# Loading the dense expert rows of a PEER layer in pairs of chunks

### What does this kernel compute?

```python
def tok_fn(args):
    xc, ec, gc = args
    act = jax.nn.gelu(jnp.einsum('td,tkd->tk', xc, u[ec]), approximate=False)
    return jnp.einsum('tk,tkd->td', gc * act, v[ec])      # v: 16384 x 2048

return lax.map(tok_fn, (xs, es, gs)).reshape(b, s, d)
...
h = h + peer_ffn(rmsnorm(h, ln_ffn[i]), peer_wq[i], peer_keys[i], peer_u[i], peer_v[i])
```

### Which lines change?

Two chunks are loaded by one DMA into one of two pair buffers, which lie where the four buffers lay; `vraw` are their halves. In DRAM the dense columns are laid out by the host so that each partition's rows of both chunks lie side by side, 11008 B. A pair's load waits once, until the low products of the chunk that lay in the second half of its buffer are done. There are two semaphores for landing instead of four, and ScalarE waits once a pair. The engines' arithmetic is the same.

```diff
-    vraw = [at(f"vraw{r}", 176 * KB + 4 * VDENSE * r, [P, VDENSE]) for r in range(VRING)]
+    vpair = [at(f"vpair{b}", 176 * KB + 8 * VDENSE * b, [P, 2 * VDENSE]) for b in range(VRING // 2)]
+    vraw = [vpair[r // 2][:, r % 2 * VDENSE:(r % 2 + 1) * VDENSE] for r in range(VRING)]
...
-    v_landed = [sem(f"v_landed{r}") for r in range(VRING)]
+    v_landed = [sem(f"v_pair_landed{b}") for b in range(VRING // 2)]
...
-            vview = v_dense.rearrange("(c q) d -> q c d", q=P)
-
-            def v_load(c, r):
-
-                sp.dma_start(vraw[r % VRING][:, :], vview[:, bass.ds(c, 1), :]
-                             .rearrange("q o d -> q (o d)")).then_inc(v_landed[r % VRING], 16)
-
-            for c in range(VBODY):
+            def v_load(n, b):
+
+                sp.dma_start(vpair[b][:, :], v_dense[bass.ds(n, 1), :, :].rearrange("o q d -> q (o d)"))\
+                    .then_inc(v_landed[b], 16)
+
+            for c in range(0, VBODY, 2):
                 if c >= VRING:
-                    sp.wait_ge(v_lo_mm, c - VRING + 1)
-                v_load(c, c)
-                if c == VRING - 1:
+                    sp.wait_ge(v_lo_mm, c + 2 - VRING)
+                v_load(c // 2, c // 2 % 2)
+                if c == VRING - 2:
                     sp.wait_ge(pp_sb, 8 + TT)
...
             with sp.Fori(1, V_TURNS) as i:
-                for r in range(VBODY):
-                    sp.wait_ge(v_lo_mm, VBODY * i + r - VRING + 1)
-                    v_load(VBODY * i + r, r)
+                for c in range(0, VBODY, 2):
+                    sp.wait_ge(v_lo_mm, VBODY * i + c + 2 - VRING)
+                    v_load(VBODY // 2 * i + c // 2, c // 2 % 2)
...
-                act.wait_ge(v_landed[r % VRING], 16 * (VBODY // VRING * i + r // VRING + 1))
+                if r % 2 == 0:
+                    act.wait_ge(v_landed[r // 2 % 2], 16 * (VBODY // VRING * i + r // VRING + 1))
...
+    v_pairs = v[:, VGATH:].reshape(NKEYS // 2, 2, P, VDENSE).transpose(0, 2, 1, 3).reshape(NKEYS // 2, P, 2 * VDENSE)
...
-                    ("peer_v_gathered", v[:, :VGATH]), ("peer_v_dense", v[:, VGATH:])):
+                    ("peer_v_gathered", v[:, :VGATH]), ("peer_v_dense", v_pairs)):
```

### What did one profiled run look like?

One profiled execution on the slowest core, in us unless ns is written; L12 is line 12 of the kernel. 1 busy time (PEld: TensorE's weight loads), 2 busy tenths in 40 slices (PEclk: granted clock), 3 DMA queues, 4 the chain that ended last, 5 costly groups with the idle time before them and its releaser, 6 DMA issues. The chain is left out here.

```text
span 1853.0 us, 23414 instructions
## 1 busy us (share of the span) xinstructions
PE 1309.9 (71%) x7393; PEld 1173.8 (63%) x7393; DVE 1456.0 (79%) x1960; ACT 788.5 (43%) x1348; POOL 830.4 (45%) x838
## 2 busy tenths in 40 slices
PE   7999999999995543000111112389999999999897
PEld 6999999988974431000111111277899999988786
DVE  5334555574368878999999999998999999989855
ACT  4323445554210013000565566864444444444554
POOL 1100000000054434555555555378888888888303
PEclk9999999999997776555555555589999999999998
DMA  7974444457599999999999999928999999999952
GB/s 243 295 220 136 137 137 136 138 204 228 179 366 411 411 406 363 368 403 394 412 407 414 405 414 406 415 100 313 381 364 372 377 368 373 371 341 370 340 187 109
DMA packets 172276, 575.04 MB, mean 310 GB/s; under 512 B 14805, under 2 KB 88870, under 8 KB 138289
## 3 DMA queue, kind: packets, MB, share of 16 engines
q0 software_dynamic: 58544, 362.96, 49.2%
q1 hardware_dynamic: 113664, 211.20, 33.2%
HBM read 569.89 MB, written 7.36 MB: 312 GB/s over the span
## 5 line engine op out<-in xcount | busy, mean ns | idle before, releaser
L1494 DVE SCALAR_TENSOR_TENSOR rows<-rows,banks 128x2048 f32<-128x2048 f32 x232 | 520.1, 2280 | 30.7 <-DMA rows<-peer_u_dram,expert 30.7
L742 POOL DMA_INDIRECT vrow<-peer_v_gathered_dram,vidx x224 | 342.6, 1530 | 74.6 <-issue 48.5
L698 POOL DMA_INDIRECT rows<-peer_u_dram,expert x232 | 221.2, 953 | 269.7 <-DVE rows L1494 178.4
L2005 PE MATMUL banks<-hot,hot 128*128 128x128 f32 x512 | 104.0, 371 | 237.3 <-ACT hot L1080 230.0
L2005 PEld LDWEIGHTS banks<-hot,hot 128*128 128x128 f32 x512 | 90.3, 267 | 251.3 <-issue 182.6
L796 ACT CAST whi<-raw 128x2048 fp32r<-128x2048 f32 x80 | 152.3, 1904 | 177.7 <-PE banks L1745 96.9
L1572 DVE SCALAR_TENSOR_TENSOR hres<-vrow,slot_coef,hres 128x672 f32<-128x672 f32 x224 | 204.9, 915 | 19.2 <-DMA vrow<-peer_v_gathered_dram,vidx 17.8
L1586 DVE TENSOR_TENSOR vlo<-vraw,vhi 128x1376 fp32r<-128x1376 f32 x128 | 202.9, 1585 | 4.0 <-issue 2.2
L2039 PE MATMUL banks<-vlo,chi 128*128 128x460 f32 x762 | 180.2, 371 | 3.1 <-DVE vlo L1586 2.8
L2032 PE MATMUL banks<-vhi,chi 128*128 128x460 f32 x762 | 180.0, 371 | 3.0 <-ACT vhi L1130 3.0
L2032 PE MATMUL banks<-vhi,clo 128*128 128x460 f32 x762 | 179.5, 371 | 0.7 <-issue 0.7
(11 more groups left out here) (271 smaller groups left out, 2699.5 us busy)
## 6 DMA issues: line engine op xcount, KB each, us to landing
vraw<-peer_v_dense_dram SPq DMA_DIRECT2D x128, 688.0 KB
raw<-w_in_dram SPq DMA_DIRECT2D x48, 1024.0 KB, 5.4
raw<-w_out_dram SPq DMA_DIRECT2D x16, 1024.0 KB, 5.6
wqraw<-peer_wq_dram SPq DMA_DIRECT2D x32, 512.0 KB, 8.5
raw<-ple_gate_dram SPq DMA_DIRECT2D x16, 1024.0 KB, 5.7
rows<-peer_u_dram,expert POOLq DMA_INDIRECT x232
vrow<-peer_v_gathered_dram,vidx POOLq DMA_INDIRECT x224
bias_by_distance<-bias_of_heads POOLq DMA_DIRECT2D x1, 3072.0 KB, 12.7
```

The lines of the kernel that those rows point to most:

```text
L698: pool.indirect_dma_start(dst[:, :], None, peer_u[0], bass.IndirectOffsetOnAxis(ap=expert[b][:, k:k + 1], axis=0))\
L742: pool.indirect_dma_start(vrow[j][:, :], None, v_gathered, bass.IndirectOffsetOnAxis(ap=idx[:, j % TT, j // TT:j // TT + 1], axis=0))\
L1494: dve.scalar_tensor_tensor(out=r[:, :], in0=r[:, :], scalar=1.0, in1=xps[tt][:, :], op0=ALU.mult, op1=ALU.mult, accum_out=dots[b][:, k:k + ...
L2005: last = pe.matmul(bank[SPREAD_BANK[m]][:, a * P:(a + 1) * P], hot2[tt][m][:, a, :], hot1[tt][m][:, a, :], start=True, stop=True)
```

### How long did it take before?

| what | value |
|---|---|
| device time of the profiled execution | 1854.95 us |
| its span | 1853.0 us |
| TensorE busy (matmul) over the span | 1309.9 us, 71% |
| VectorE busy | 1456.0 us, 79% |
| ScalarE busy | 788.5 us, 43% |
| GpSimd busy | 830.4 us, 45% |
| dense stage (casts of `vhi` to last sums), in the span | 1253 to 1740 us |
| TensorE busy in that stage | 480.25 of 487 us, granted clock 1.00 |
| VectorE, ScalarE busy in that stage | 456.63 us, 215.66 us |
| from 1303 to 1400 us: TensorE busy, DMA share, rate | 97.00 of 97 us, 0.99, 376 GB/s |
| from 1400 to 1500 us | 100.00 of 100 us, 0.98, 373 GB/s |
| from 1500 to 1600 us | 100.00 of 100 us, 0.99, 371 GB/s |
| from 1650 to 1740 us | 86.48 of 90 us, 0.98, 366 GB/s |

### What was expected?

In the dense stage TensorE was taken to set the pace, with DMA engines 98 to 99% busy. Late pairs, 8.3 us instead of 7.5 over 62 pairs, add 50 us, less some 5: 45 us, so 1893 us, range 1858 to 1935.

### What happened to the run time?

Change in run time: +4.3%.

The changed kernel takes 1932.57 us, the median of four runs (1916.38 to 1935.22), against 1849.94 us for the kernel before in the same comparison (1847.97 to 1853.44). The ratio is 1.0426, with a 95% interval of 1.0366 to 1.0486: 83 us slower. The profiled execution took 1931.15 us, with a span of 1929.4 us.

The account below looks back on a forecast made before the run.

Parts of the forecast that it names:

- TensorE sets the pace at 3.75 us a chunk: Middle of the dense stage: TensorE is busy 100 of 100 us, a chunk takes 3.75 us, DMA engines 98 to 99% busy.
- the pair must land within 6.0 us: Dense loads: first product due 7.5 us after release, less cast 1.35 and some 0.15 for semaphores, leaves 6.0 us.
- The 7.9 us: Dense loads before the change: a load must have landed about two chunks or 7.9 us after its release.
- the pair alone takes 5.9 us: Pair load with little beside it: 1.9 us plus 3.0 us a MB, 5.9 us for 1376 KB, so it just fits.
- gathered rows stretch the landing: Dense stage: the pair shares full DMA engines with four gathered rows of 336 KB, so landing is estimated at 7.6 us.
- the late landings cost 50 us in all: Dense stage: two turns last 16.6 us, 8.3 us a pair instead of 7.5, which adds 50 us over 62 pairs.
- The way to the other side: Dense stage: longer runs move more, pairs land in time, TensorE's 6 us idle go: 1843 us; faster by over 0.3%: 0.06.
- 5 us that were taken off for waits that fall together: Dense stage: some 5 us of waits fall in with the added 50 us, leaving 45 us.

### Why was the prediction right, and a term too small?

The prediction put the change at 45 us slower, because a pair's load would land too late; it was 83 us. The main cause of the measured outcome is the lost lead, the time between the release of a load and the moment by which it must have landed. With two pair buffers a load of 1376 KB is released two chunks, 7.5 us, before its first product is due, and has to land within 6.0 us; beside the gathered rows the late ones took 7.1 to 9.8 us. With the same large loads in four pair buffers the kernel took 1849.59 us in its profile and was 0.7% above the kernel before over its runs, where the change is 4.3% above it.

- That TensorE sets the pace at 3.75 us a chunk, with the DMA engines full beside it, was right. So a late load goes straight into the time, and TensorE fell from 97.00 busy us to 86.61 in the same 97 us window.
- That the pair must land within 6.0 us, by two chunks less cast and semaphores, was right. The 7.9 us that it set beside this for before are counted otherwise, to the time at which the cast starts when nothing is late; counted like the 6.0 us, a load had three chunks less 1.5 us, 9.8 us. Two runs shortened the lead of a pair's first cast to the same 6.0 us with single loads. With the two loads released together the kernel was 29 us slower; with the loads released as before but waited for in pairs, 50 us. That this makes 79 of the 83 us doesn't show that the two add up.
- That the pair alone takes 5.9 us, from the landings of two quiet loads, was nearly right. With an eighth of the gathered bytes beside it a late pair landed in 5.8 to 6.4 us. A page of the Trainium skill, "DMA: Bandwidth & Descriptors", in its section "Anatomy of one DMA — SWDGE (gpsimd) path", has a fit of about 2.0 us fixed plus the bytes at 436 GB/s, which would make an estimate of 5.2 us for 1376 KB. These loads are issued another way, and the measurement decides: 5.2 us would have fitted, 6.2 doesn't quite.
- That gathered rows stretch the landing was right, but 7.6 us was too short. The 22 loads on the chain of waits in the stage (the work that ended last, followed back) took 7.07 to 9.75 us, 8.43 in the mean. These are not all pairs, only those that were late. Each delays TensorE by what it takes beyond 6.0 us, 22 x 2.4 = 53 us. Halving the gathered bytes took 58 us off the kernel's loss.
- That the late landings cost 50 us in all came out right by luck. The prediction let every second pair be late, 31 times 1.6 us; there were 22 times 2.4 us. Two errors cancelled.
- What a stall does to TensorE after it is over was left out. On the chain, 7 groups of 12 high products (one at the stage's start, six after a late load) took 3.9 to 4.3 us instead of 2.5, with a mean granted clock of 0.59 to 0.66 in them: 11.5 us more. Another 23 groups, most of them after a shorter gap, took 2.6 to 2.8 us, 6 us more. In all that is some 71 us. At 3.75 us a chunk the stage from first to last chunk would have taken 476 us; it took 557.5, so it lost 81 us, where it had lost 8 before. The 10 us between 71 and 81 weren't followed one by one.
- The way to the other side, that longer runs let the DMA engines move more, didn't happen. Before, they moved 370 GB/s at a busy share of 0.98 in the stage's middle; with long runs and enough lead it was again 370 at 0.98. With the pair loads read in short runs the kernel was 1.0479 of before, with long ones 1.0426, with overlapping intervals. The Trainium skill's page "DMA: Bandwidth & Descriptors", section "Bandwidth", advises loads of 1 MiB and more. This case doesn't bear that out: in this stage the engines were already full with loads of 688 KB, and with 1376 KB no gain shows.

So the forecast of 45 us fell short of 83, as far as it was followed, by a term that was missing, the slow restart of TensorE (17.5 us), and by 5 us that were taken off for waits that fall together, which no run shows. The landing time was mis-sized too (7.6 us against 8.4 in the mean of the late ones), but fewer pairs than assumed were late. The time came out near the upper end of the range.

### What carries over to other kernels?

Count the lead of a load from its release to the first use of its first byte, not the bytes in the ring. Merging two loads in the same memory takes lead at both ends: the first half is released later, and isn't usable until the second has landed. If the DMA engines are full, compare the shortened lead with the landing time under load, not with that of a quiet load, and add what a stall costs the matrix engine after it is over: here 17.5 us, a third of what the late landings cost themselves.

### What did the runs show of the hardware?

- DMA engines that are full can run empty by the order of the releases alone. With the same bytes, the rate in the stage fell from 370 to 315 GB/s and swung between 426 and 147 GB/s within 10 us. The gathers couldn't fill the gaps, since their buffers wait for VectorE, which waits for the same late cast: GpSimd's wait for VectorE grew from 22.8 to 84.7 us in the window from 1303 to 1700 us, and VectorE's wait for the cast was 62.6 us in it.
- Loads of 688 KB, two of them released together, took 6.2 to 8.1 us to land where they were late in this stage, though 512 KB took 3.4 us with little beside it. Loads of 1376 KB took 7.1 to 9.8 us in the same place. So half the load didn't land in half the time, with gathered rows and the other half of the pair beside it.
- TensorE's clock can fall in the middle of steady work after a short stall. After 2.27 us of idle time the granted clock averaged 0.60 over the next 4.3 us (1 us windows within it show 0.50, 1.2 GHz), and the 12 products took 4.33 us instead of 2.50. It happened after eight gaps of 1.98 to 2.96 us, but not after three of 1.95, 2.20 and 2.98 us. After 1.15 us of idle time elsewhere in the same stage the group took 2.76 us. TensorE's busy time over the span grew from 1309.9 to 1332.6 us with the same products.
